# Four feed-forward passes with held-back down products, two root buffers and a wider look-ahead for side jobs, in a decoder layer on eight cores

### What is the reference?

```python
def reference(x, mem, positions, ...):
    # x (4, 4096, 1024) f32; mem (4, 256, 1024); D_FF = 2816 = 22 x 128
    h = x + 0.5 * swiglu(rmsnorm(x, ffn1_norm), ffn1_w_gate, ffn1_w_up, ffn1_w_down)
    z = rmsnorm(h, mix_norm) @ w_in
    c_q, c_kv, k_rope, z_pool = jnp.split(z, split_pts, axis=-1)      # 256, 128, 64, 512
    a = mla_group(c_q, c_kv, k_rope, positions, ...)  # 4 heads, causal, latent keys and values
    p = pool_group(z_pool, pool_w, pool_scale)        # trailing means of 2, 4, 8, 16 tokens, less the token
    h = h + jnp.concatenate([a, p], axis=-1) @ w_out
    h = h + memory_cross_attention(rmsnorm(h, xattn_norm), rmsnorm(mem, mem_norm), w_mq, w_mkv, w_mo)
    h = h + 0.5 * swiglu(rmsnorm(h, ffn2_norm), ffn2_w_gate, ffn2_w_up, ffn2_w_down)
    return rmsnorm(h, final_norm)

def swiglu(x, w_gate, w_up, w_down):
    return (jax.nn.silu(x @ w_gate) * (x @ w_up)) @ w_down
```

### What does the change do?

The 22 hidden blocks are cut into passes of 5, 5, 6 and 6 instead of 5, 5, 5, 5 and 2, and the special code for the short pass with its own weight buffers goes. The downs of a step are not issued at its end but put into a list, which is emptied once `LAG` = 2 units of the next step have been issued, or when the next tile isn't normed yet, or when no activation block is free. The activation blocks become 20 freely assigned slots instead of 15 fixed ones. The root of a norm has two buffers instead of one. `AHEAD` goes from 0.4 to 1.2 us, so side jobs of ScalarE and VectorE may be put in the queue behind jobs that still run or wait there. Steps with several tiles take three hidden blocks of one tile before the next tile in the last pass, and in the first pass if there are three tiles.

```diff
-PASSES = [(0, 5), (5, 10), (10, 15), (15, 20), (20, 22)]
-SHORT = 4
+NAT = 20
+PASSES = [(0, 5), (5, 10), (10, 16), (16, 22)]
+LAG = 2
...
-            self.steps = _steps((0, (0, 1, 2), (0,), True), (0, (0, 1, 2), (1, 2, 3, 4), False), (0, (3, 4, 5), ALL, False),
-                                (0, (6, 7), ALL, True), (1, (5,), ALL, True), (1, (6,), (0, 1, 2, 3), True),
-                                (1, (7,), (0, 1, 2, 3), True), (1, (6, 7), (4,), True))
+            self.steps = _steps((0, (0, 1, 2), (0,), True), (0, (0, 1, 2), (1, 2, 3), False), (0, (3, 4, 5), ALL, False),
+                                (0, (6, 7), ALL, True), (1, (5,), ALL, True), (1, (6,), (0, 1, 2), True),
+                                (1, (7,), (0, 1, 2), True), (1, (6, 7), (3,), True))
...
-    AHEAD = 0.4
+    AHEAD = 1.2
...
-    def get(self, P):
-        i = min(range(len(self.items)), key=lambda n: P.when(*self.items[n][1]))
+    def get(self, P, limit=99):
+        i = min((n for n in range(len(self.items)) if self.items[n][0] < limit), key=lambda n: P.when(*self.items[n][1]))
...
-    sq_slots, rstd = Slots(range(3)), Slots([0])
+    sq_slots, rstd = Slots(range(3)), Slots(range(2))
...
-        _, left = rstd.get(P)
+        ri, left = rstd.get(P)
+        P.norm[n] = (C, N, gcol, dtot, banks, ri)
...
+    pend = collections.deque()
+    since = [0]
...
+    def unit(si, f, t):
+
+        which, ts, j, viaexp = steps[si]
+        w = W[t]
+        u = (si, f, t)
+        first = (which, t) not in seen
+        if first:
+            if ("xn", which, t) not in flags:
+                yield from flush()
+            yield from wait_for(("xn", which, t))
+            seen.add((which, t))
+        r = max(when(("wgu", (si, f))), staged([("xn", (("f2" if which else "f1", t), c)) for c in range(8)]))
+        yield "pe", r, TWO
+        (bg, fg), (bu, fu) = P.take(), P.take()
...
+        lim = NAT if len(ts) == 3 else 14
+        if all(i >= lim for i, _ in at_slots.items):
+            yield from flush()
+        i, left = at_slots.get(P, lim)
+        at_slot[u] = i
+        yield "dve", r
+        put("dve", "gu", u, dve_us(w), r, b=bu, slot=q, left=left, x=i)
+        P.give(bu, ("gu", u))
+        sg_ring[q] = ("gu", u)
+        since[0] += 1
+
+    def down(si, t, m, ends):
+        which, ts, j, _ = steps[si]
+        f0, f1 = PASSES[j]
+        us = [(si, f, t) for f in range(f0, f1)]
+        slot = dn_slot[si, m]
+        r = max(when(("wd", (si, m))), staged([("gu", u) for u in us]))
+        yield "pe", r, ONE
+        b, freed = P.take()
+        put("pe", "down", (si, t, m), pe_us(W[t], f1 - f0), r, b=b, freed=freed, slot=slot, x=[at_slot[u] for u in us])
+        r = when(("down", (si, t, m)))
+        yield "dve", r
+        put("dve", "h", (si, t, m), dve_us(W[t]), r, b=b)
+        h_ev[t, m] = ("h", (si, t, m))
+        P.give(b, ("h", (si, t, m)))
+        if m == 7:
+            for u in us:
+                at_slots.put(at_slot[u], ("down", (si, t, 7)))
+            if final_step[which, t] == si:
+                flags.add(("ffn", which, t))
+        if ends:
+            dn_free.append((slot, (("down", (si, t, m)),)))
+            dn_fill()
+
+    def flush():
+        while pend:
+            yield from down(*pend.popleft())
 
     def ffn():
         gu_free.extend((i, None) for i in (1, 2, 3, 4))
         gu_fill()
         for si in range(len(steps)):
             yield from ffn_step(si)
+        yield from flush()
 
...
+        def after():
+            if since[0] >= LAG:
+                yield from flush()
+
+        since[0] = 0
+        dn_fill()
+        group = f1 - f0 if si == 0 else 3 if nt == 3 and j == 0 or nt > 1 and j == 3 else 1
+        for fa in range(f0, f1, group):
+            fs = range(fa, min(fa + group, f1))
+            for t in ts:
                 for f in fs:
+                    yield from unit(si, f, t)
+                    yield from after()
+                if fs[-1] == f1 - 1:
+                    gu_done(t)
+            for f in fs:
+                release(f)
+        yield from flush()
+        flags.add(("step", si))
+        for m in range(8):
+            for n in range(nt):
+                pend.append((si, ts[n], m, n == nt - 1))
 
...
```

More of the change, by code:

```diff
@@ L27 @@
 NSC = 122
-ARENA = 214 * K
+ARENA = 215 * K + 64
 class Core:
@@ L47, in __init__ @@
             self.home = {t: t for t in range(5)}
-            self.steps = _steps((0, (0, 1, 2), (0,), True), (0, (0, 1, 2), (1, 2, 3, 4), False), (0, (3, 4), ALL, True),
+            self.steps = _steps((0, (0, 1, 2), (0,), True), (0, (0, 1, 2), (1, 2, 3), False), (0, (3, 4), ALL, True),
                                 (1, (0, 1), ALL, True), (1, (2,), (0, 1), True), (1, (2, 3), (2, 3), True),
-                                (1, (3, 4), (0, 1), True), (1, (4,), (2, 3), True), (1, (2, 3, 4), (4,), True))
+                                (1, (3, 4), (0, 1), True), (1, (4,), (2, 3), True))
             xn = [(0, 0, 0), (0, 1, 1), (0, 2, 2), (0, 3, 0), (0, 4, 1), (1, 0, 0), (1, 1, 1), (1, 2, 0), (1, 3, 1), (1, 4, 2)]
@@ L55, in __init__ @@
         self.nring = 5 if late else 3
-        self.extra = 4 if late else 2
+        self.extra, self.extra_wd = (4, 4) if late else (2, 3)
         self.parts = {0: 4, 1: 2, 2: 2, 3: 2, 4: 2, 5: 4, 6: 4, 7: 4}
@@ L61, in _steps @@
     return [(which, tiles, j, viaexp) for which, tiles, js, viaexp in rows for j in js]
-ALL = (0, 1, 2, 3, 4)
+ALL = (0, 1, 2, 3)
 class Job:
@@ L286, in timetable @@
     h_ev = {}
-    sq_slots, rstd = Slots(range(3)), Slots([0])
+    sq_slots, rstd = Slots(range(3)), Slots(range(2))
     def norm(n, evs, N, gcol, dtot, dst_left=(), banks=()):
         C = len(evs)
-        P.norm[n] = (C, N, gcol, dtot, banks)
+        P.norm[n] = (C, N, gcol, dtot, banks, None)
         held = None
@@ L321, in norm @@
             put("dve", "xn", (n, c), dve_us(N), r, left=dst_left if c == 0 else ())
-        rstd.put(0, ("xn", (n, C - 1)))
+        rstd.put(ri, ("xn", (n, C - 1)))
     ring = Slots(range(core.nring))
@@ L377, in timetable @@
         gu_wait.extend((si, f) for f in range(*PASSES[j]))
-        if j != SHORT:
-            dn_wait.extend((si, m) for m in range(8))
-    wl_left = [None]
+        dn_wait.extend((si, m) for m in range(8))
     def gu_fill(head=False):
@@ L395, in dn_fill @@
             left = () if ev is None else ev
-            P.dma("pool", "wd", (si, m), "wd%d" % i, 128 * 640 * 4, when(*left), slot=i, left=left)
+            f0, f1 = PASSES[steps[si][2]]
+            P.dma("pool", "wd", (si, m), "wd%d" % i, 128 * (f1 - f0) * 128 * 4, when(*left), slot=i, left=left)
     sg_ring = [None, None]
@@ L400, in timetable @@
     sg_n = [0]
-    at_left = [None]
+    at_slots = Slots(range(NAT))
+    at_slot = {}
     seen = set()
@@ L406, in timetable @@
             final_step[which, t] = si
+    pend = collections.deque()
[13 more added lines that the diff above has]
+        (bg, fg), (bu, fu) = P.take(), P.take()
+        put("pe", "gate", u, pe_us(w, 8), r, b=bg, freed=fg, slot=gu_slot[si, f], x=first)
+        yield "pe", 0.0
+        put("pe", "up", u, pe_us(w, 8), b=bu, freed=fu, slot=gu_slot[si, f])
+        q = sg_n[0] % 2
+        sg_n[0] += 1
+        old = sg_ring[1 - q] if sg_mode[0] != viaexp else sg_ring[q]
+        sg_mode[0] = viaexp
+        left = (old,) if old is not None else ()
+        r = when(("gate", u), *left)
+        yield "act", r
+        if viaexp:
+            put("act", "ex1", u, act_us(w), r, b=bg, slot=q, left=left, table="exp")
+            yield "act", when(("ex1", u))
+            put("act", "ex2", u, act_us(w), when(("ex1", u)), slot=q, table="exp")
+            yield "act", when(("ex2", u))
+            put("act", "sg", u, act_us(w), when(("ex2", u)), slot=q, table="exp")
+            yield "dve", when(("sg", u))
+            put("dve", "gs", u, dve_us(w), when(("sg", u)), b=bg, slot=q)
+            P.give(bg, ("gs", u))
+            r = when(("up", u), ("gs", u))
+        else:
+            put("act", "sg", u, act_us(w), r, b=bg, slot=q, left=left, table="silu")
+            P.give(bg, ("sg", u))
+            r = when(("up", u), ("sg", u))
+        lim = NAT if len(ts) == 3 else 14
[8 more added lines that the diff above has]
+        since[0] += 1
@@ L412, in ffn @@
             yield from ffn_step(si)
+        yield from flush()
     def ffn_step(si):
-        which, ts, j, viaexp = steps[si]
+        which, ts, j, _ = steps[si]
         f0, f1 = PASSES[j]
         nt = len(ts)
[L418 to L471, removed]
@@ L482, in gu_done @@
                 flags.add(("gu", which, t))
[L484 to L491, removed]
-                for f in fs:
[L493 to L519, removed]
+        def after():
[7 more added lines that the diff above has]
+            for t in ts:
+                for f in fs:
+                    yield from unit(si, f, t)
[9 more added lines that the diff above has]
```

(62 more changed lines are left out.)

### What did one profiled run look like?

The page is one execution under the profiler, slowest core; times in us unless marked ns, Lnnn a source line. Parts: engine busy times, 40 slices in busy tenths (PEclk is TensorE's granted clock), DMA queues, the critical chain, the costliest instruction groups (busy, mean ns, idle before and its releaser), DMA issues.

```text
span 2021.1 us, 28033 instructions; the slowest of 8 cores (1911.4 to 2021.1 us)
## 1 busy us (share of the span) xinstructions
PE 1852.1 (92%) x8362; PEld 790.8 (39%) x8362; DVE 1046.8 (52%) x1691; ACT 761.8 (38%) x1351; POOL 202.2 (10%) x384
## 2 busy tenths in 40 slices
PE   5999999959999999999999888898988899988996
PEld 1445544423444444444434333333333233333442
DVE  3666441644424426655665556555665455663445
ACT  5512322243220012544545434544443444443333
POOL 0121120100001101011010000101100111100210
PEclk9999999989999999999999999999999999988998
DMA  8499976333433323364323223447534465612952
GB/s 216 69 187 176 177 142 168 48 89 99 105 68 57 52 49 48 63 137 79 82 39 65 45 79 105 66 91 101 86 87 129 95 96 85 92 46 59 148 94 90
DMA packets 102185, 192.24 MB, mean 95 GB/s; under 512 B 26512, under 2 KB 51472, under 8 KB 100880
## 3 DMA queue, kind: packets, MB, share of 16 engines
q0 software_dynamic: 54720, 116.09, 37.0%
q1 hardware_dynamic: 47312, 74.26, 11.6%
HBM read 287.24 MB, written 19.14 MB: 152 GB/s over the span
## 4 chain that ended last, share of the span: by engine, by line
PE 73%; DVE 7%; DMA 7%; ACT 6%; issue 4%; SPq 1%; DVEq 0%; ACTq 0%; POOL 0%; POOLq 0%
PE ps L1173 32%; PE ps L1186 18%; PE ps L1241 4%; PE ps L1286 3%; PE ps L1302 3%; PE ps L1291 3%; PE ps L1326 2%; PE ps L1317 2%; DMA arena<-pos 2%; DVE arena L1499 2%; PE ps L1196 2%; PE ps L1343 2%; DMA arena<-win_s 1%; DVE arena L1514 1%; ACT arena L1385 1%
## 5 line engine op out<-in xcount | busy, mean ns | idle before, releaser
L1173 PE MATMUL ps<-arena 128*128 128x512 bf16 x3872 | 871.1, 381 | 6.6 <-DVE arena L1499 5.7
L1173 PEld LDWEIGHTS ps<-arena 128*128 128x128 bf16 x3872 | 374.8, 98 | 465.9 <-issue 31.7
L1186 PE MATMUL ps<-arena 128*128 128x512 bf16 x1936 | 461.8, 386 | 47.4 <-DVE arena L1514 39.8
L1526 DVE SCALAR_TENSOR_TENSOR arena<-ps,arena 128x512 f32<-128x512 f32 x440 | 295.2, 689 | 129.1 <-PE ps L1186 128.4
L1514 DVE TENSOR_TENSOR arena<-ps,arena 128x512 bf16<-128x512 f32 x242 | 166.7, 691 | 285.1 <-PE ps L1173 192.3
L1452 ACT ACTIVATE arena<-ps 128x512 bf16<-128x512 f32 (+3 forms) x336 | 178.8, 570 | 331.0 <-PE ps L1291 263.7
L1186 PEld LDWEIGHTS ps<-arena 128*128 128x128 bf16 x1936 | 184.2, 99 | 293.5 <-issue 98.9
L1504 DVE TENSOR_TENSOR arena<-ps,arena 128x512 f32<-128x512 f32 x125 | 86.4, 691 | 280.7 <-ACT arena L1390 280.7
L1675 POOL DMA_DIRECT2D arena<-wgu x129 | 68.2, 529 | 1268.6 <-PE ps L1173 1109.7
L1395 ACT ACTIVATE arena<-ps 128x512 bf16<-128x512 f32 x117 | 69.0, 597 | 326.2 <-PE ps L1173 324.3
L1644 DVE TENSOR_TENSOR arena<-arena 128x512 f32<-128x512 f32 (+3 forms) x312 | 189.5, 654 | 0.0
(11 more groups left out here) (98 smaller groups left out, 877.6 us busy)
## 6 DMA issues: line engine op xcount, KB each, us to landing
arena<-wgu POOLq DMA_DIRECT2D x130, 512.0 KB, 5.3
arena<-wd POOLq DMA_DIRECT2D x192, 160.0 KB, 3.4
arena<-win_s SPq DMA_DIRECT2D x46, 256.0 KB, 4.9
arena<-x SPq DMA_DIRECT2D x16, 512.0 KB, 6.4
arena<-x SPq DMA_DIRECT2D x8, 1024.0 KB, 14.4
arena<-wo_s SPq DMA_DIRECT2D x24, 256.0 KB, 2.8
arena<-xk_s SPq DMA_DIRECT2D x24, 256.0 KB, 2.8
arena<-vo_s SPq DMA_DIRECT2D x24, 256.0 KB, 2.7
```

The lines of the kernel that those rows point to most:

```text
L1173: mm = pe.matmul(ps[:, b, :], lhsT=M.WGU[j.slot][:, g, c, :], rhs=xn[:, c, :], start=c == 0, stop=c == 7)
L1186: mm = pe.matmul(ps[:, b, :], lhsT=wt[:, fl * 128:(fl + 1) * 128], rhs=M.AT[fl * nt + i], start=fl == 0, stop=fl == f1 - f0 - 1)
L1526: dve.scalar_tensor_tensor(out=h, in0=ps[:, b, :], scalar=0.5, in1=h, op0=ALU.mult, op1=ALU.add).then_inc(sem["h"], 1)
```

### How fast was the old version?

| what | us |
|---|---|
| three runs: median, lowest, highest | 2318.74, 2031.4, 2324.08 |
| the profiled execution | 2023.0 |
| span of its slowest core (core 5, a late one) | 2021.1 |
| spans of the other late cores (1, 3, 7) | 2015.3, 2010.0, 2016.8 |
| spans of the early cores (0, 2, 4, 6) | 1916.7, 1917.7, 1920.0, 1911.4 |
| TensorE busy on core 5 | 1852.1 (92%) |
| VectorE, ScalarE, GpSimd busy | 1046.8, 761.8, 202.2 |
| mean granted TensorE clock of core 5 | 0.964 |

### What was predicted before the run?

The prediction took TensorE to bound the kernel, with only its idle time and slower stretches removable. It summed 2023 - 30 (downs' waits) - 12 (norm sums' waits) - 13 (slower matmuls) to about 1968 us, range 1930 to 2010.

### Faster or slower?

The edit saved 5.8% of the run time.

The changed kernel takes 1908.0 to 1915.8 us where the kernel before takes 2028.3 to 2031.4 (2020.6 to 2040.1 over all the comparisons below): ratio 0.942, interval 0.937 to 0.947, about 117 us less. (Now and then an execution of any of these kernels takes up to 15% longer; such executions are left out of every number here.) The forecast was 1968 us.

The account below looks back on a forecast made before the run.

Parts of the forecast that it names:

- the floor: TensorE's gate, up and down products, 871 and 462 us of a 2021 us span; their number stays with four passes.
- a side term: Norm sums' 39.4 us wait for ScalarE's squares: side jobs queued earlier and two root buffers save 12 us.
- the main term: Step ends, where downs wait 39.8 us for the last unit: units of the next step fill the wait, saving 30 us.
- The clock term: Down, gate and up matmuls slower than in an unbroken stretch: fewer gaps give back 13 us of 70.
- The 88 additions that vanish: VectorE evictions, 440 to 352, 0.69 us each, 61 us: mostly off the path, counted as nothing.
- The rival: Tile 6 has four units fewer under tile 7's attention, held-back downs delay norms: costs 30 us, time 2045; slower 0.09.

### Why was the prediction right in direction and half the size?

The direction and the floor held: TensorE bounds the kernel, its 8362 matmuls stay, and the gain is TensorE's idle time (169.0 to 97.2 us on the slowest core) and its busy time (1852.1 to 1817.1 us). The size did not: 55 us were forecast, 42 of idle and 13 of busy time, and about 117 were measured; between the two spans 71.8 are idle and 35.0 busy time.

**The main cause is the wider look-ahead, which the forecast took for a side term.** I had counted 12 us for it and the second root buffer together, read from one row, the norm sums' wait of 39.4 us for ScalarE's squares. Put back alone in the changed kernel, the look-ahead costs about 78 us (0.942 to 0.980 of the kernel before, 1995 us); put alone into the kernel before it brings 45 (ratio 0.978). What it works by is told apart by a run and a window. Limited to ScalarE and VectorE jobs it keeps nearly all its worth (1919 us, ratio 0.945), so it is not earlier transfers. And between 930 and 1650 us TensorE gets through 3142 matmuls with it and 2909 without, at a granted clock of 0.98 against 0.96, so that the last score matmul starts at 1648 instead of 1752 us. A rule that shuts out a side job whose engine is busy for more than 0.4 us beyond TensorE's next free time shuts it out behind a single VectorE job (0.69 us) or ScalarE job (0.57 to 0.63 us); that this is how the side streams fell behind is worked out from those durations and agrees with the counts. The failed step is that I took the worth of the look-ahead from the one wait row that names a side stream. Side streams that come late show as many small rows: on core 5 before, the pooling mixer's product (8.2 us), the cross-attention's scores (4.6 us), the attention's weighted values (4.2 us), and as matmuls at a lower clock. The norm sums' row itself only fell from 39.4 to 33.6 us.

**The sum added its terms as if each stood alone, and a third of the gain comes only from two of them together.** The new feed-forward part (passes, held-back downs, free activation blocks, new order inside the steps) brings 28 us without the look-ahead, the look-ahead 45 without it, both together 110 (ratio 0.946), so 37 us belong to neither alone. On top of the look-ahead the feed-forward part is worth 65 us, against 82 for the look-ahead on top of the feed-forward part. Those 37 us show as idle time of TensorE: in one execution of each kernel, with the look-ahead alone it falls by 14 us, with the feed-forward part alone by 8, with both by 65, while the busy time adds up. With a look-ahead of 0.4 us the feed-forward part takes 33 us off the idle time before the downs and 11 off that before the input projection, but 35 us of idle time come back elsewhere, 10.7 of them in the norm sums' wait (50.1 us); with 1.2 us that wait is 33.6. The forecast also left out a wait of 20.9 us of the input projection for its weights, 17.0 of it in one piece: after the change it is 4.9 us.

**The held-back downs, which I took for the main term at 30 us, are worth about 3 us of the end on top of the four passes, if anything.** The row did as forecast: the wait for the last product fell from 39.8 to 3.6 us. But the downs then waited 19.5 us for their weights instead of 4.3, so the idle time before them fell by 23 us (47.4 to 24.7). With the downs put back at the end of their step alone, the kernel keeps a ratio of 0.943 against 0.942 (1918 and 1919 us): there the downs wait 22 us for the product, not 40, and TensorE, idle for 14 us more, is busy for 11 us less, which is not explained. Five passes with held-back downs reach 1927 us, four passes without holding back and without groups 1926; the kernel before with only the look-ahead and the second root stays at 1980. What the first two have in common besides, above all the freely assigned activation blocks, was not taken out alone.

**The clock term was mis-read.** I took 225 ns per gate or up matmul and 239 per down, against 216 and 220 ns in an unbroken stretch, as 70 us of slow clock. The gate and up group is 870.7 us after, as long as before (871.1), though the granted clock rose from 0.964 to 0.980. Most of the difference is no time at all: in the trace a matmul has a duration of 379 ns while the next starts 216 ns after it, so eight of them followed by another line's count 1.89 us, 56 count 12.25. The Trainium skill (Trainium Kernel Development and Optimization, Performance Expectations) says that matmul busy time is a bad metric for how close a kernel is to its roofline, the best the engine could do, because matmuls are pipelined. This row agrees. By these durations each unbroken stretch of a line counts 163 ns of tail. The trace before has 166 such stretches of gate and up matmuls and 196 of downs, so by this estimate 27 and 32 us of the 70 are tails. After the change the downs lie in 110 stretches, and that is 14 of the 19 us by which their group fell (462 to 443 us).

What is left of the 70 us is a slow clock, at least in part. The end of the kernel before shows it (start, us, group of matmuls, idle before):

```profile
1982.97 3.40 PE L1186 MATMUL ps<-arena 128*128 128x512 bf16 x15 [2.06 <-DVE arena L1514]
1986.20 7.07 PE L1173 MATMUL ps<-arena 128*128 128x512 bf16 x32
1993.11 0.38 PE L1186 MATMUL ps<-arena 128*128 128x512 bf16 x1
1995.54 5.08 PE L1186 MATMUL ps<-arena 128*128 128x512 bf16 x15 [2.05 <-DVE arena L1514]
```

Two equal sets of 15 matmuls, each after an idle time of 2.1 us, take 3.40 and 5.08 us. Windows of 3 us inside the two sets show why (the granted clock stands after POOL's entry):

```profile
1983.00:1986.00 3.00, 3.00 (x15) 1.39 (x16) 2.54 (x5) 0.00 (x0) 0.00 (x0) 1.00 0.00 0
1996.00:1999.00 3.00, 3.00 (x8) 1.06 (x7) 2.50 (x4) 0.00 (x0) 0.00 (x0) 0.50 0.00 0
```

TensorE is busy throughout both, but gets through 15 matmuls or parts of them in one and 8 in the other: the granted clock is 1.00, the 2.4 GHz level, and then 0.50, the 1.2 GHz level. The Trainium skill (TensorE: Matmul & The Clock Gate, Part 1) has these two levels, and the trace agrees. After the change the same end has no such gap:

```profile
1829.70 10.36 PE ps L1195 x48
1840.06 34.53 PE ps L1184 x160
```

That is 216 ns for each matmul over 45 us. All of TensorE's busy time taken together fell by 35.0 us; I had counted 13 for this. About 13 of the 35 are again tails, by the same estimate: TensorE's work as a whole lies in 180 unbroken stretches before and in 100 after. The other 22 agree with the clock: 266 bf16 matmuls of 512 columns lasted over 0.4 us before, 160 after.

**What held.** The 88 additions that vanish took 59 us off VectorE (295.2 to 236.1). I had counted nothing for them, and they are worth little of the end: with five passes, and so all 440 additions and more step ends, the ratio is 0.952 against 0.942, about 19 us for the additions and the step ends together, in intervals that just overlap. The rival, that four fewer units under the last attention would leave TensorE without work, did not come about: the attention ended earlier instead.

Left open: why the feed-forward part in its new form has more matmuls ready for TensorE while the input projection's weights are loaded (80 against 16), and how much each of its pieces brings by itself once the look-ahead is there.

### What carries over to other kernels?

Where a timetable mixes side streams into a main stream, look first at the rule by which a side job is let in: a limit shorter than one job of the busy engine can hold the side streams back wherever that engine is in use, and its cost is then not in one wait row but in the number of matmuls done per stretch. Count the instructions of the bounding engine in equal windows with and without the rule, and test the rule alone before the large rewrite. Test it with the rewrite as well: two parts that take idle time from the same engine need not add up, since a gap that one closes can come back as a wait for what the other would have brought in time. A wait that is filled by moving work away from it can return as a wait for the moved work's own data, so the row that falls has to be set against the rows that rise.

### What was not expected of the hardware?

The granted clock rose on all cores as TensorE's idle time went: on the even cores, which have less work, from 0.968 to 0.976 before to 0.992 to 0.994 after, on the odd ones from 0.964 to 0.968 to 0.980 to 0.984. An idle time of 2.1 us ahead of 15 downs was followed by a granted clock of 1.00 once (3.40 us) and by one of 0.50 for most of the next time (5.08 us), 12.6 us later in the same trace.
